# A two-block transformer layer in one program: setup order, early loads, a split turn, and second experts summed by token

## What was changed

Five places.

1. `setup`: SP sends the first `w_ada` block ahead of its parameter pieces. TensorE transposes x before the parameters, and makes the sum of squares ahead of the first row step; GpSimd adds the squares in pairs, so that the sum has four products. ScalarE squares first and takes over the scaling of three of the eight tiles at the end.
2. `merge1b`: SP issues the loads of the router's weights and of the second context at its start (they were in `router1`).
3. `router1`: SP loads five of the first experts' blocks here. The logits are made tile by tile, 36 experts on partitions, as soon as a tile is shifted, copied by VectorE, and turned by two transposes in the next block. ScalarE shifts the tiles first and copies the context after that.
4. `moe1`: the five blocks are only waited for. The turn is split: the gate is turned between the two halves of `down`, the up part after the second.
5. `moe2`: the scatter puts tokens on partitions (`selT` is the stationary operand, the expert's rows the moving one of 512 columns), with four products an expert for eight, and the first expert's products start the sums, so that the zero products go. While experts 11 to 13 run, TensorE and VectorE put the gain and `xT` into rows by token. At the end ScalarE squares each half of the sums with an accumulating instruction, VectorE scales and adds, and SP stores; `add_normed` after `moe2`, and the stage `finish`, go.

```diff
 setup, SP:
                     sp.dma_start(xin[:, i, :], src).then_inc(xl, 16)
+                ring.send(sp, 1)
                 for tile, row, m, v in pieces[1::2]:
...
 setup, GpSimd:
+                for k in range(0, KT, 2):
+                    pool.wait_ge(squared, k + 2)
+                    pool.tensor_tensor(sq[:, k, :], sq[:, k, :], sq[:, k + 1, :], ALU.add).then_inc(paired, 1)
...
 setup, ScalarE:
+                act.wait_ge(steps, 4)
+                for k in range(5, KT):
+                    for v, (a, b) in enumerate(((CTX, TOK), (0, CTX))):
+                        act.activation(self.hT[:, k, a:b], self.hT[:, k, a:b], ACT.Identity, scale=self.gain1[:, k, v:v + 1],
+                                       bias=self.mod1[:, k, v:v + 1])
...
 router1, SP and TensorE:
+                for b in range(3, 8):
+                    if b == 7:
+                        sp.wait_ge(c2turned, KT)
+                    w, e = self.moe1_block(b)
+                    sp.dma_start(self.expert_slots[b - 3].rearrange("p (k c) -> p k c", c=D if w == "down" else 512),
+                                 self.moe1_rows()[w][e]).then_inc(self.expert_pre[b - 3], 16)
...
+                for k in range(KT):
+                    pe.wait_ge(shifted, k + 1)
+                    ins = pe.matmul(ps[0:n, 1, 0:SEQ], wr[:, k, :], self.h2[:, k, :], start=k == 0, stop=k == KT - 1)
...
-                    for k in range(KT):
-                        ins = pe.matmul(ps[:, c, 0:n], self.h2[:, k, c * P:(c + 1) * P], wr[:, k, :], start=k == 0, stop=k == KT - 1)
+                    ins = pe.transpose(ps[:, c, 0:n], self.logits1T[0:n, c * P:(c + 1) * P], self.ident[0:n, 0:n])
...
 moe1, SP and TensorE:
+                    with sp.If(again_at > 0):
+                        for b in range(3, n_slots):
...
+                    for b in range(3, n_slots):
+                        sp.wait_ge(self.expert_pre[b - 3], again_at * 16 + 16)
                         sp.sem_inc(loaded[b], 16)
...
                         down(it, e, 0)
+                        if e < last:
+                            turn_gate(it, e + 1)
                         down(it, e, 1)
                         if e < last:
-                            turn(it, e + 1)
+                            turn_up(it, e + 1)
                         scatter(it, e)
...
 moe2, TensorE:
-                    for o in range(KT):
-                        ins = pe.matmul(acc(o), yq[:, o, :], selT[e % 2], start=False, stop=e == last, skip_group_check=True)
+                    for c in range(2):
+                        for h in range(2):
+                            ins = pe.matmul(acc(c, h).rearrange("p (k n) -> p k n", k=4), selT[e % 2][:, c * P:(c + 1) * P],
+                                            yq[:, 4 * h:4 * h + 4, :], start=e == 0, stop=e == last, skip_group_check=True)
...
-                pe.wait_ge(zeroed, 1)
                 pe.wait_ge(hkept, KT)
-                for b in range(4):
-                    pe.matmul(ps[:, 4 + b, :], zero[:, 0:P], zero, start=True, stop=False, skip_group_check=True)
...
 moe2, ScalarE and VectorE at the end, for each half c of the tokens:
+                    act.activation(slots[0][:, c * D:(c + 1) * D], ps[:, 4 + 2 * c:6 + 2 * c, :].rearrange("p b n -> p (b n)"), ACT.Square,
+                                   accum_out=mean_sq[:, c:c + 1]).then_inc(squared, 1)
+                    act.activation(rstd[:, c:c + 1], mean_sq[:, c:c + 1], ACT.Sqrt, scale=1.0 / D, bias=self.eps2[:, 0:1]
+                                   ).then_inc(rooted, 1)
+                    dve.reciprocal(rstd[:, c:c + 1], rstd[:, c:c + 1]).then_inc(inverted, 1)
+                    dve.scalar_tensor_tensor(res, ps[:, 4 + 2 * c:6 + 2 * c, :].rearrange("p b n -> p (b n)"), rstd[:, c:c + 1],
+                                             gain_row, ALU.mult, ALU.mult).then_inc(scaled, 1)
+                    dve.tensor_tensor(by_tile, by_tile, x_rows(c), ALU.add).then_inc(kept, 1)
```

More of the change, by code:

```diff
@@ L632, in gain, with modulate @@
                                         ALU.add, ALU.mult)
-    def modulate(self, dve, h, gain, mod):
-        for k in range(KT):
+    def modulate(self, dve, h, gain, mod, n):
+        for k in range(n):
             for v, (a, b) in enumerate(((CTX, TOK), (0, CTX))):
@@ L1545, in router1 @@
+        A.take(2, D)
+        norm_at = A.at
+        g, c2sq, eps = A.take(KT), A.take(KT, CTX), A.take(1)
+        assert A.at <= self.A.end - 2 * KT * CTX - CTX - 232 - 5 * 4096
+        xl, c2turned, c2squared, c2summed, eps_set = (self.ctx2_loaded, S("context_turned"), S("context_squared"),
                                                       S("context_summed"), S("eps_set"))
-        def loads(block):
+        gained, scaled, shifted, lmade = S("gain"), S("scaled"), S("shifted"), S("logit_rows_made")
@@ new lines, in _ @@
+            @block.scalar
+            def _(act):
+                for k in range(KT):
+                    act.wait_ge(scaled, k + 1)
+                    act.activation(self.h2[:, k, :], self.h2[:, k, :], ACT.Identity, bias=self.mod1[:, 24 + k, 0:1]).then_inc(shifted, 1)
+                for b in range(4):
+                    act.wait_ge(c2turned, 2 * b + 2)
+                    act.activation(c2raw[:, 2 * b:2 * b + 2, :], ps[:, 4 + b, :].rearrange("p (k t) -> p k t", k=2), ACT.Copy)
+            @block.vector
@@ L1708, in _ @@
                 sp.sem_inc(again, 48)
-        slots = held + [A.take(4096) for _ in range(n_slots - 3)]
+        assert A.at <= self.A.end - 2 * KT * CTX - CTX - 232 - 5 * 4096
+        slots = held + self.expert_slots
         rounds = nc.values_load(self.rounds[0:1, 0:1], min_val=1, max_val=SEQ // CAP)
-        src = {w: d["w_" + w].rearrange("e (p k) f -> e p k f", p=P) for w in ("gate", "up", "down")}
-        def block_at(b):
-            if b < 2:
-                return ("gate", "up")[b], 0
-            e, t = divmod(b - 2, 3)
-            return ("gate", "up", "down")[t] if e < N_EXP - 1 else "down", e + (t < 2 and e < N_EXP - 1)
+        src, block_at = self.moe1_rows(), self.moe1_block
         n_blocks = 3 * N_EXP
```

267 lines of the change are left out of this document (136 added, 131 removed).

## The computation

```python
# first block, setup: the six modulation rows and the first norm
sh1, sc1, g1, sh2, sc2, g2 = modulation(c, w_ada, b_ada)     # silu(c) @ w_ada + b_ada; the same for c_ctx
h_lat = rms_norm(x, norm1_g) * (1.0 + sc1) + sh1
h_ctx = rms_norm(ctx, norm1_g) * (1.0 + csc1) + csh1
...
x = x + g1 * mix_lat
h2 = rms_norm(x, norm2_g) * (1.0 + sc2) + sh2
# first experts: 4 groups of 8, best group, its two best experts per token
g_logits, e_logits = h2 @ w_group + b_group, h2 @ w_router + b_router
for e in range(32):                                          # d_expert 512
    out += combine[:, e:e+1] * ((silu(h2 @ w_gate[e]) * (h2 @ w_up[e])) @ w_down[e])
x = rms_norm(x + g2 * out, final_norm_g)
...
# second block: 16 experts of width 1024, each takes its 32 best tokens
aff = softmax(h @ w_router)
top_aff, top_idx = top_k(aff.T, 32)
ye = ((silu(xe @ w_e_gate) * (xe @ w_e_up)) @ w_e_down) * top_aff
ffn = zeros(256, 1024).at[top_idx].add(ye)
return hx + g2 * rms_norm_2(ffn, norm_ffn_post)
```

## Where the time went without the edit

| | |
|---|---|
| median of three runs | 2391.97 us |
| the profiled execution | 2391.9 us, span 2390.1 us |
| busy share of the span: TensorE, its weight loads, VectorE, ScalarE, GpSimd | 87%, 58%, 34%, 15%, 6% |
| moved by DMA | 564 MB, 236 GB/s over the span |
| mean granted TensorE clock | 0.928 |

### One profiled run, no edit

The page is one execution under the profiler, slowest core; times in us unless marked ns, Lnnn a source line. Parts: engine busy times, 40 slices in busy tenths (PEclk is TensorE's granted clock), DMA queues, the critical chain, the costliest instruction groups (busy, mean ns, idle before and its releaser), DMA issues. The chain is left out here.

```text
span 2390.1 us, 26905 instructions
## 1 busy us (share of the span) xinstructions
PE 2090.6 (87%) x11050; PEld 1379.9 (58%) x11050; DVE 809.1 (34%) x1712; ACT 361.4 (15%) x602; POOL 141.7 (6%) x209
## 2 busy tenths in 40 slices
PE   6988998985899978888888899779999899888876
PEld 3477467642688864455555476546888545444433
DVE  4267157376744122111111124675111321111102
ACT  1122023001211021111111121102120211000001
POOL 0004004100100000000000010013000100000000
PEclk9999999996999989999999999889999899889888
DMA  8340250222077338999999932100434689999993
GB/s 319 106 176 1 84 210 1 79 107 106 1 281 281 122 111 373 428 431 430 431 430 430 420 116 101 71 1 13 158 106 158 267 360 429 429 429 430 429 429 160
DMA packets 112076, 564.16 MB, mean 236 GB/s; under 512 B 11037, under 2 KB 17889, under 8 KB 86885
## 3 DMA queue, kind: packets, MB, share of 16 engines
q1 hardware_dynamic: 111566, 562.56, 58.3%
q10 hardware_dynamic: 407, 0.13, 0.0%
HBM read 561.62 MB, written 1.05 MB: 235 GB/s over the span
## 5 line engine op out<-in xcount | busy, mean ns | idle before, releaser
L652 PE MATMUL ps<-arena 128*128 128x256 f32 (+1 forms) x2304 | 637.8, 438 | 27.0 <-PEq L336 15.3
L652 PEld LDWEIGHTS ps<-arena 128*128 128x128 f32 x2304 | 439.9, 192 | 216.0 <-issue 165.7
L2729 PE MATMUL ps<-arena 128*32 128x512 f32 x1024 | 139.3, 666 | 36.2 <-DMA arena<-in_w_e_up 32.0
L1790 PE MATMUL ps<-arena 128*32 128x512 f32 x1024 | 124.7, 603 | 9.1 <-issue 9.0
L2003 PE MATMUL ps<-arena 128*128 128x256 f32 (+1 forms) x448 | 127.5, 445 | 3.4 <-DMA arena<-in_w_in 1.8
L1832 PE MATMUL ps<-arena 128*128 128x256 f32 x512 | 128.6, 407 | 0.7 <-ACT arena L1880 0.7
L592 DVE SCALAR_TENSOR_TENSOR arena<-arena 128x512 f32<-128x512 f32 x168 | 123.8, 751 | 4.6
L1832 PEld LDWEIGHTS ps<-arena 128*128 128x128 f32 x512 | 102.2, 205 | 16.3 <-ACT arena L1880 1.6
L2003 PEld LDWEIGHTS ps<-arena 128*128 128x128 f32 x448 | 85.1, 191 | 44.8 <-issue 33.3
L2729 PEld LDWEIGHTS ps<-arena 128*32 128x32 f32 x1024 | 29.4, 116 | 123.3 <-issue 86.5
L1823 PE MATMUL ps<-arena 128*32 128x512 f32 x512 | 68.2, 603 | 32.0 <-ACT arena L1880 22.6
(11 more groups left out here) (447 smaller groups left out, 2446.9 us busy)
## 6 DMA issues: line engine op xcount, KB each, us to landing
arena<-in_w_gate SPq DMA_DIRECT2D x34, 2048.0 KB, 25.4
arena<-in_w_in SPq DMA_DIRECT2D x33, 2048.0 KB, 7.7
arena<-in_w_up SPq DMA_DIRECT2D x33, 2048.0 KB, 27.2
arena<-in_w_down SPq DMA_DIRECT2D x32, 2048.0 KB, 23.2
arena<-in_w_e_gate SPq DMA_DIRECT2D x32, 2048.0 KB, 28.9
arena<-in_w_e_up SPq DMA_DIRECT2D x32, 2048.0 KB, 25.1
arena<-in_w_e_down SPq DMA_DIRECT2D x32, 2048.0 KB, 32.6
arena<-in_w_ada SPq DMA_DIRECT2D x12, 2048.0 KB, 9.2
```

The source lines that it names most:

```text
L652: ins = pe.matmul(self.ps[:, n % NBANK, 0:cols], lhsT(w, k), rhs(w, k), start=k == 0, stop=k == kt - 1)
L1790: ins = pe.matmul(ps[q * CAP:(q + 1) * CAP, bank, :], x[:, 2 * q + i, :], mat(b, w)[:, 2 * q + i, :], start=i == 0, stop=i == 1, skip_grou ...
L2729: ins = pe.matmul(ps[q * CAP:(q + 1) * CAP, n, :], xe[e // pair % 2][:, 4 * h + q, e % pair * CAP:(e % pair + 1) * CAP], mat(b)[:, q, n * ...
```

## Expected

It took the setup and second experts as DMA-bound, the first experts as just TensorE-bound. Terms -6.1, -10.7, -14.7, -1.5 and -14.7 sum to -47.7, from 2391.9 to 2344 us; own range 2336 to 2353 (chance 0.60), wider 2332 to 2360.

## Timing with the edit

The kernel now needs 1.5% less time.

The changed kernel takes 2356.8 us (median; 2355.7 to 2359.9) against 2391.9 before, a ratio of 0.985 [0.983, 0.987]. The forecast was 2344: the gain is 35 us where I had 47.7. So the time lies above the forecast's own range (2336 to 2353) and inside the wider one (2332 to 2360). The profiled executions, which the table compares, have spans of 2390.1 and 2358.1 us. Each row is the time from the event above it to its own, read from the timelines.

What follows compares the result with a forecast made beforehand.

Steps and rivals of the forecast that it cites:

- Setup: Setup: x turned before the parameters, fewer sum products, scaling shared; hgrn's first product at 40.5 against 46.6, -6.1 us.
- covered: Setup: the GpSimd cast of the tables and the copy of x move beside other work and cost nothing.
- Router: First router: loads issued earlier and logits made tile by tile, done at 878.5 against 889.2, -10.7 us.
- moves as one: First router: choice, ranks and context squares behind the logits all shift together by the -10.7 us.
- First experts: First expert stage: split turn and preload make DMA the limit, 446.7 us for 461.4, -14.7; TensorE waits for last blocks.
- Second experts' start: Second experts: zero products go but first rows wait for the selection; -1.5 us, between -3.3 and +4.
- the rows of TensorE before them stay: Second experts' start: the reason given for taking -1.5 us, nearer the gain than the +4 bound.
- End: From the last scatter to the end: 12.7 us instead of 27.4, -14.7; bounds -12 and -16.
- The clock or the parameters: Rival: clock at the second experts' start or late parameters in the setup take back 6 us, 2350; chance 0.20.
- The change doesn't do what it says there: Rival, first experts: queue runs dry or preloads hinder the router, stage gives 3 us or less, 2356; chance 0.09.
- No wall: Rival, first experts: DMA blocks come faster than 4.88 us, 7.3 us more gain, 2337; chance 0.07.
- slower by the clock: Rival, first experts: TensorE's clock falls once DMA paces it; 2387 at 0.87, 2429 at 0.80; chance 0.04.

Runs made afterwards that it cites:

- run 1: The changed kernel again, with no edit: 2357.9 us, 0.985 of the kernel before.
- run 2: The changed kernel with the gate's turn back behind both halves of `down` in the first experts, preload kept: 2366.2 us, 0.988.
- run 3: The changed kernel with the five blocks loaded in the first experts again, the later wait for them kept: 2373.4 us, 0.991.
- run 4: The changed kernel without the preload, SP sending the five loads and going on, split turn kept: 2368.2 us, 0.989.
- run 5: The changed kernel with four unread products of 512 columns ahead of the second experts' first rows: 2352.8 us, 0.983.
- run 7: The changed kernel with ssd_in's first three blocks loaded in place of the first experts' needless re-load: 2354.3 us, 0.983.
- Run 9: The changed kernel with ssd_in's early blocks, four unread products, router squares on ScalarE, row step 0 between sum products, cast in hgrn's first block: 2344.1 us, 0.980.
- run 8: The changed kernel with the router's squares on ScalarE a block earlier and GpSimd's setup cast after VectorE's scalings: 2357.0 us, 0.984.
- run 10: Run 9 plus four more unread products, three in the second router and one in the second experts: 2341.3 us, 0.979.

## Review

### Why the prediction went as it did

**Setup (-6.1, measured -2.2).** The order of events was right, three terms were too small. The parameters came at 17.5 instead of 16. The sum, priced at 3.6 us, took 5.4, because the clock fell to 1.2 GHz in it (0.50 from 20 to 22); in run 1 it took 3.7. So row step 0 started 3.3 us late, and with it the issue of the fourth w_ada block, which I had put near 23: it went out at 26.5 and the step that needs it started 7.7 us later, near the 7.5 that I had set. (My 34.8 for the end of the row steps should have been 34.5, from 30.5 and the 4.0 us that step 3 and its turns take before the change, 34.94 to 38.94.) I had also left the GpSimd cast "covered": it cost the scalings 1.7 us. In the seven executions that have this setup unchanged (after, and runs 1 to 5 and 7) hgrn's first product comes at 41.3 to 44.6, that is -2.0 to -5.3; the profiled one is among the worse. Run 9, which mends the order and the cast, reaches 40.5, the forecast's place.
The Trainium skill ("SBUF — State Buffer", SBUF: two separate sides) says that VectorE, in some of its instructions, and GpSimd share one pair of ports under an exclusive lock, and that the one that comes second stands for the other's whole instruction. The trace agrees: the scaling of 2.08 us starts 0.16 us after the cast and ends 0.14 us after it, and in the router the steps of VectorE stretch beside GpSimd's squares while its reductions keep their 0.16 us.

**Router (-10.7, measured -11.4).** Right in the sum by luck, through misses against each other. The context was turned in 1.94 us (I had kept 3.42) and the logits ran at full clock (3.64 us; I had taken 4.9). Against that the choice took 1.9 us more, because the squares that had lain beside the logits met it, and the ten products of the ranks ran at half the clock, 2.32 us for 1.27. The step that failed is that everything behind the logits "moves as one"; run 8 shows that it did not.

**First experts (-14.7, measured -11.7; -7.8 to -11.7 over five executions).** That TensorE and DMA are both at their limit there is right, and runs 2 and 4 show it: one edit alone gives at most 2.6 us. DMA came a little late: the third re-load was down 449.2 to 451.2 us after the first freed slot (forecast 446.7). The step that failed is the one behind it, that the stage then ends and TensorE idles 7 us for the re-load. SP did stand for the re-load in the profiled execution and in run 8, but for 1.9 and 2.0 us; in the three others it was down 1.9 to 3.3 us before ssd_in's load went out. TensorE then waited 2.0 to 3.9 us for `w_in`. It has 15 to 20 us of work after its last wait for a block, about as much as the three re-loads take, and the waits on DMA inside the stage, for which my sum had no term, end in that chain: 13.2 to 20.3 us over these executions, from the middle of the stage on. So the two engines end the stage almost together, and run 7, in which ssd_in does not wait for the re-load, gains 2.8 us on the mean and not 7.

**Second experts' start (-1.5, measured 0.0).** The table's 0.0 is 1.7 us of luck in the second router's logits (3.61 us for 5.30) against +1.7 for the edit itself: the upper side of the bounds that I had given. In the eight executions that have this start as changed, whatever their logits did, it takes 20.6 to 20.7 us from the second experts' first instruction to the first freed slot, against 18.9 before. I chose the wrong side of the range by holding to "the rows of TensorE before them stay". By the rule of the Trainium skill ("TensorE: Matmul & The Clock Gate", Part 1: The HAM clock gate), which the prediction set against this, the zero products paid for a warm array; runs 5 and 10 agree in kind, though with 1.7 us, not 4.

**End (-14.7; -14.4 from the last scatter on).** Right, term by term: half a scatter 1.85 us (1.8), scaling 1.28 (1.3), adding 1.23 (1.25). (The terms add up to 8.70, not the 8.75 that I wrote.) The DMA-bound part ahead of it, which I had unchanged, was 1.4 us longer in this execution.

**What was not in the sum.** The clock's +5.4 in the ssd stages. With one trace of the kernel before there was no row for it; that its three times lay 5.5 us apart (2391.73 to 2397.2) was a hint that I left out. Of the 15.7 us between forecast (47.7) and the traces (32.0), 5.4 are this; 3.9 lie in the setup, 3.0 in the first experts, 1.7 in the second experts up to the last scatter and at the end, 1.5 at their start, 0.8 ahead of the router, and 0.7 came back in the router.

**The rivals.** "The clock or the parameters" was in part what happened, in both its places. "The change doesn't do what it says there" has the nearest time, 2356, but only by coincidence: the stage gave 7.8 to 11.7 us and not 3 or less, and the router took 21.8 us with the preloads and 21.7 in runs 3 and 4 without them. "No wall" is out, DMA stands at 428 GB/s; "slower by the clock" is out at 0.97.

### What to carry to other kernels

Where DMA is full through a whole stage and TensorE never waits for it, both are the bound: an edit on either alone can measure as next to nothing (here 2.6 us and none, against 8 to 12 for both), so try them together. Before pricing the end of a stage by its last transfer, follow the work that still hangs on the last block but one. When an edit lets an engine start earlier, look up what the engines that it now meets do, as GpSimd beside VectorE here, and give what only the clock decides its own range.

### What the runs showed that I had not expected

- The same stretch of code, with the same waits, took 496.5 to 502.6 us in twelve executions, all of it in TensorE's busy time and the granted clock.
- Products that nobody reads, put where TensorE would stand, were worth their time though they ran mostly at half the clock themselves: the first rows behind them were at full clock, 1.7 us in run 5, and another 1.6 there in the one execution of run 10.
- One GpSimd instruction can cost VectorE nearly its whole length: 2.08 us for a scaling of 0.33.
